# Two-layer transformer block, one core: three input projections of the mixers at another place in the order of steps

### What is the reference?

```python
for l in range(2):
    x = x + 0.5 * swiglu(rms_norm(x, ...), ...)
    h = rms_norm(x, mix_norm[l])
    pa, pb, pc, pd = jnp.split(h @ w_in[l], IN_SPLITS, axis=-1)   # 768, 416, 768, 512 columns
    ya = neighbourhood_mixer(pa, ...)    # A: 4 heads, q k v
    yb = mla_mixer(pb, ...)              # B: latent, expanded to q k v
    yc = diff_mixer(pc, ...)             # C: two softmaxes a head, w = p0 - lam * p1
    yd = gqa_mixer(pd, ...)              # D: rms norm of q and k, rotary, 4 q heads, 2 kv heads
    x = x + jnp.concatenate([ya, yb, yc, yd], axis=-1) @ w_out[l]
    x = x + 0.5 * swiglu(rms_norm(x, ...), ...)
    x = rms_norm(x, final_norm[l])
```

### What does the change do?

It moves steps in `ORDER`. Projection 9 stood after unit 3's softmax and now stands after unit 5's scores. Projection 8 stood after the square sums of A's output and now stands between the transposed probabilities and the value product of unit 5. Projection 7 is now the only one left between units 3 and 4. With them move three steps of group D: its square sums from ahead of unit 4's scores to behind unit 7's, its preparation from behind unit 5's scores to behind unit 7's softmax, and its turn from behind unit 7's scores to between the value products of units 6 and 7. The weight slots follow the order of the steps.

```diff
-         ("score", 3), ("soft", 2), ("soft", 3), ("proj", 9), ("prep", "B"), ("proj", 7), ("probs", 2),
-         ("norm", "yA"), ("proj", 8), ("probs", 3), ("pv", 2), ("turn", "B"), ("pv", 3), ("norm", "D"),
-         ("score", 4), ("score", 5), ("prep", "D"), ("soft", 4), ("probs", 4), ("pv", 4), ("soft", 5),
-         ("probs", 5), ("pv", 5), ("score", 6), ("score", 7), ("turn", "D"), ("soft", 6), ("soft", 7),
-         ("probs", 6), ("prep", "yA"), ("norm", "yB"), ("probs", 7), ("pv", 6), ("pv", 7), ("norm", "yC"),
+         ("score", 3), ("soft", 2), ("soft", 3), ("prep", "B"), ("proj", 7), ("probs", 2),
+         ("norm", "yA"), ("probs", 3), ("pv", 2), ("turn", "B"), ("pv", 3), ("score", 4), ("score", 5),
+         ("proj", 9), ("soft", 4), ("probs", 4), ("pv", 4), ("soft", 5), ("probs", 5), ("proj", 8), ("pv", 5),
+         ("score", 6), ("score", 7), ("norm", "D"), ("soft", 6), ("soft", 7), ("prep", "D"),
+         ("probs", 6), ("prep", "yA"), ("norm", "yB"), ("probs", 7), ("pv", 6), ("turn", "D"), ("pv", 7), ("norm", "yC"),
```

### What does the profiler show before the change?

The page is one execution under the profiler, slowest core; times in us unless marked ns, Lnnn a source line. Parts: engine busy times, 40 slices in busy tenths (PEclk is TensorE's granted clock), DMA queues, the critical chain, the costliest instruction groups (busy, mean ns, idle before and its releaser), DMA issues.

```text
span 1423.6 us, 22830 instructions
## 1 busy us (share of the span) xinstructions
PE 1315.9 (92%) x9318; PEld 1225.8 (86%) x9318; DVE 789.9 (55%) x887; ACT 648.8 (46%) x890; POOL 76.3 (5%) x68
## 2 busy tenths in 40 slices
PE   5999989987899999699998898789999969999997
PEld 4999979976699999599997897669999969999996
DVE  4555564875545555555455578554555543456655
ACT  5434345744543333533334475444333344466643
POOL 1200011200000000000000120000000000000000
PEclk9999998975899999799999898589999979999999
DMA  8876563320355565355556342034656545534452
GB/s 264 220 202 200 183 210 108 119 90 0 119 153 202 182 201 181 120 193 183 188 195 210 99 128 90 0 119 151 203 179 203 180 141 176 176 107 134 151 176 104
DMA packets 169876, 222.03 MB, mean 156 GB/s; under 512 B 5648, under 2 KB 152720, under 8 KB 169680
## 3 DMA queue, kind: packets, MB, share of 16 engines
q1 hardware_dynamic: 165040, 211.37, 46.4%
q10 hardware_dynamic: 2688, 7.24, 1.4%
q0 software_dynamic: 2080, 2.48, 1.2%
HBM read 219.97 MB, written 3.42 MB: 157 GB/s over the span
## 4 chain that ended last, share of the span: by engine, by line
PE 81%; DVE 9%; ACT 5%; issue 3%; DMA 1%; POOL 0%; POOLq 0%; SPq 0%; ACTq 0%; DVEq 0%
PE pj L416 18%; PE pj L420 17%; PE pj L419 17%; PE acc L416 7%; PE acc L419 7%; PE acc L420 7%; PE acc L525 3%; PE acc L505 2%; ACT w_hi L768 2%; DVE w_lo L1060 1%; ACT probs L867 1%; PE tr L517 1%; PE tr L403 1%; DVE probs L1277 1%; DVE hT_lo L1071 1%
## 5 line engine op out<-in xcount | busy, mean ns | idle before, releaser
L1060 DVE TENSOR_TENSOR w_lo<-raw,w_hi 128x2048 fp32r<-128x2048 f32 (+2 forms) x207 | 458.4, 2215 | 375.8 <-ACT w_hi L768 374.3
L768 ACT ACTIVATE w_hi<-raw 128x2048 fp32r<-128x2048 f32 (+2 forms) x207 | 383.3, 1852 | 323.2 <-PE pj L416 292.7
L416 PE MATMUL pj<-hT_hi,w_hi 128*128 128x256 f32 x1696 | 476.4, 281 | 1.2 <-DVE w_lo L1060 1.2
L419 PE MATMUL pj<-hT_lo,w_hi 128*128 128x256 f32 x1696 | 474.4, 280 | 0.0
L420 PE MATMUL pj<-hT_hi,w_lo 128*128 128x256 f32 x1696 | 474.2, 280 | 0.0
L416 PEld LDWEIGHTS pj<-hT_hi,w_hi 128*128 128x128 f32 x1696 | 322.7, 190 | 7.4 <-issue 4.0
L419 PEld LDWEIGHTS pj<-hT_lo,w_hi 128*128 128x128 f32 x1696 | 322.7, 190 | 1.5
L420 PEld LDWEIGHTS pj<-hT_hi,w_lo 128*128 128x128 f32 x1696 | 324.0, 191 | 0.0
L416 PE MATMUL pj<-w_hi,hT_hi 128*128 128x256 f32 (+1 forms) x496 | 145.8, 294 | 14.6 <-DVE hT_lo L1071 13.9
L419 PE MATMUL pj<-w_lo,hT_hi 128*128 128x256 f32 (+1 forms) x496 | 143.6, 290 | 0.0
L420 PE MATMUL pj<-w_hi,hT_lo 128*128 128x256 f32 (+1 forms) x496 | 143.5, 289 | 0.0
(11 more groups left out here) (164 smaller groups left out, 1362.3 us busy)
## 6 DMA issues: line engine op xcount, KB each, us to landing
raw<-in_w_in SPq DMA_DIRECT2D x47, 1024.0 KB, 5.4
raw<-in_ffn_w_gate SPq DMA_DIRECT2D x44, 1024.0 KB, 5.4
raw<-in_ffn_w_up SPq DMA_DIRECT2D x44, 1024.0 KB, 5.5
raw<-in_ffn_w_down SPq DMA_DIRECT2D x44, 1024.0 KB, 4.8
raw<-in_w_out SPq DMA_DIRECT2D x12, 1024.0 KB, 4.9
raw<-in_w_proj_a SPq DMA_DIRECT2D x4, 512.0 KB, 3.4
raw<-in_w_proj_b SPq DMA_DIRECT2D x4, 512.0 KB, 3.8
raw<-in_w_proj_c SPq DMA_DIRECT2D x4, 512.0 KB, 3.4
```

Of the source, the lines that this page charges most:

```text
L416: ins = pe.matmul(out, lhs[0], rhs[0], start=first, stop=False, **kw)
L419: pe.matmul(out, lhs[0], rhs[1], start=False, stop=False, **kw)
L768: act.activation(w_hi[r % RING][:, 0:w], raw[r % RING][:, 0:w], ACT.Copy).then_inc(hi_set, 1)
L1060: dve.tensor_tensor(w_lo[r % RING][:, 0:w], raw[r % RING][:, 0:w], w_hi[r % RING][:, 0:w].bitcast(F32), ALU.subtract).then_inc(lo_set, 1)
```

### How long did it take before?

| | before |
|---|---|
| time, median of 3 runs (lowest to highest) | 1408.56 us (1408.4 to 1414.32) |
| span of the profiled execution | 1423.6 us |
| PE busy, share of the span | 1315.9 us, 92% |
| DVE busy | 789.9 us, 55% |
| ACT busy | 648.8 us, 46% |
| chain that ended last, by engine | PE 81%, DVE 9%, ACT 5%, issue 3% |
| PE busy per 4 us, 276 to 296 us | 4.00, 4.00, 3.99, 3.67, 4.00 |
| PE busy per 4 us, 324 to 332 us | 0.52, 1.11 |
| PE granted clock per 4 us, 312 to 324 us | 0.50, 0.50, 0.50 |

### What did the forecast say?

The mixer was taken as bound by a chain alternating VectorE and TensorE. Per layer 6.4 + 2.5 - 0.5 = 8.4 us lost, upper case 17 for two layers, taken as 14: 1422 us, range 1411 to 1430.

### What happened to the run time?

The kernel now needs 1.7% more time.

| | before | change |
|---|---|---|
| time, median | 1408.48 us | 1434.67 us |
| lowest to highest of 4 runs | 1407.56 to 1414.32 | 1429.12 to 1442.93 |
| ratio, 95% interval | | 1.0166 [1.0121, 1.0211] |
| span of the profiled execution | 1423.6 us | 1431.6 us |
| PE busy | 1315.9 us | 1299.6 us |

The change made the kernel slower, by 1.2 to 2.1% in this series. The work is the same; the order is worse. Of the three projections only two, 9 and 8, stand at another place; projection 7 stays between units 3 and 4. Executions of one and the same kernel spread, before from 1403.66 to 1424.60 us in a later series (one more, at 1426.13, counts as slow and is left out where executions are pooled), and the profiled execution of before lay near the upper end; so the spans of two single profiles (8 us apart) must not be subtracted, and stages are compared instead.

A forecast was written before the change was run, and what follows sets the result against it.

The forecast's parts named there:

- Square sums cost 2.5 us: Units 6 and 7: group D's square sums, moved there, wait for ScalarE's exponentials, about 2.5 us lost per layer.
- From unit 7's softmax to unit 8's scores 11.6 us instead of 5.2: Unit 8's scores wait for group D's preparation 6.8, turn D 2.1, value product 1.7, A's output turn 1.0: 6.4 us more.
- The old place gains about 2 us: Ahead of unit 4's scores: turn B begins about 2.3 us earlier, but TensorE's clock falls earlier; gain about 2.
- At unit 6's scores the kernel stands about 0.5 ahead: Units 4 and 5: two projections cost 11.4 us, old waits and sooner clock recovery pay about 10; about 0.5 ahead.
- 14 instead of 17: Both layers: upper case 17 us lost, taken as 14 because a clock that stays up in part would return some.
- The other side: Moved projections keep full clock through units 4 and 5, gaining some 12 us per layer, about 1402 us; faster 0.08.

### Why the direction was right and the size too small

The main cause is as forecast: **VectorE's work for group D was moved from a place where VectorE had slack into the chain of units 6 and 7.** From unit 6's scores to unit 8's the mixer takes 25.9 us after the change, 17.5 to 17.8 before, in each of the two layers: 16.4 us of the loss. With these steps moved late alone, and the projections where they were, the kernel took 1434.74 us against 1415.55, and this stretch 26.5 to 26.9 us. With group D's gains and rotation left out of the changed kernel the stretch fell by 5.2 and 5.4 us, and 5.2 us of VectorE's work were left out. In the old place the work had cost nothing, as the second layer shows, where the granted clock was 0.88 with it and without: units 4 and 5 took 14.20 us with it and 14.19 when it was moved late alone.

The forecast summed 8.4 us per layer: 8.9 lost behind unit 6's scores, 0.5 gained ahead of them. It then took 14 us for both layers instead of 17. Point by point:

- *Square sums cost 2.5 us between unit 7's maxima and unit 6's softmax.* About right: 3.2 us (326.3 to 329.48), with 1.97 of it the wait for ScalarE.
- *From unit 7's softmax to unit 8's scores 11.6 us instead of 5.2.* About right: 334.09 to 345.21 is 11.1, so 5.9 more instead of 6.4. 3.2 and 5.9, less 1.0 that unit 6's faster scores give back (1.73 us, 2.74 before), make 8.1; measured were 8.1 to 8.4 a layer, where 8.9 had been summed.
- *The old place gains about 2 us, since turn B can begin earlier but the clock falls.* Right: unit 2's to unit 4's scores went from 26.1 to 23.3 and 23.7, and the clock fell to half (0.50) ahead of turn B, which took 3.71 us for its 16 transposes.
- *At unit 6's scores the kernel stands about 0.5 ahead in each layer, since waits and a clock that recovers sooner pay 10 of the 11.4 us that the two projections cost among units 4 and 5.* This is the step that failed. They paid about 7.8: averaged over two profiles of each kernel, units 4 and 5 take 42.3 us for both layers instead of 35.2, 7.1 more, while the old place gives back 5.2. So the kernel stands 1.9 us behind for both layers, not 1.0 ahead. The rows behind this price were all of the first layer, where these units took 19.9 us at a mean granted clock of 0.59. In the second layer they took 16.3 us at 0.73 and in another execution 14.2 at 0.88, and there little was left for the clock to pay; after the change they take 21.0 to 21.3 at 1.00 in both layers. The waits that the projections fill were short: 2.37 and 0.83 us before, 0.88 and none after.
- *14 instead of 17, as a clock that stays up in part would return some.* This failed too. The clock had been counted already in the 10 us above. It did stay up through units 4 and 5 (1.00), but behind unit 6's scores TensorE waited 10.77 us for VectorE and was granted 0.50 from then until unit 8's scores. All it returned there was the 1.0 us at unit 6's scores.
- *The other side, 12 us gained per layer if the clock stays at full.* The condition came true, 1.00 in both layers of both profiles, and the gain did not. The most that the clock was seen to be worth there is 5.7 us (19.9 at 0.59, 14.2 at 0.88), and the projections' own time was larger.

Sum by the traces, both layers, from unit 2's to unit 8's scores: 141.1 us in two profiles of the change, 124.0 and 121.6 before, so 17.1 to 19.5 us or 1.2 to 1.4%. That lies within both measured intervals, 1.0166 [1.0121, 1.0211] and, from a second timing of the change, 1.0125 [1.0077, 1.0173]. Whole mixers, from one scaling by the rms norm to the next, differ by 10.5 to 18.7 us (359.4 and 356.3 against 345.9 and 340.7), as the stretch behind unit 8's scores ran from 40.5 to 45.1 us in these four traces.

The first medians are 26 us apart, some 8 more than the 18 of the traces, and that part of the miss lies in no term of the forecast. Much of it is the first median of the kernel before, 1408.48 us from four executions. Later series of that kernel had medians of 1415.55, 1413.27 and 1415.84. All its executions pooled, 45 of them, have a median of 1413.8 us, the ten of the change 1432.2: 18 us apart. Outside the stretch from unit 2's to unit 8's scores no profile of the change is longer than one of before (1290.5 and 1287.6 us against 1299.6 and 1290.9).

The runs of parts fit less well in size. With group D late alone the stretch from unit 2's to unit 8's scores grew by 15 us in both layers together and the time by about 22; with projection 9 moved behind unit 5's scores, and group D's square sums and preparation behind it, by 7 and 13. In each of those two profiles one feed-forward stage ran some 4 us longer, which may be part of it; single profiles can't settle that.

On the clock the Trainium skill says, in "TensorE: Matmul & The Clock Gate", section "HAM oscillation — how this bites in real kernels", that a wait for a DMA between blocks of matmuls can drop the array to the lower clock, so that the next block starts slow. The traces agree for waits on VectorE: 0.50 behind the waits of 4.97 and 10.77 us. What they add is that filling such waits can cost more than it returns: with the projections among units 4 and 5 the clock was 1.00, and the stretch still took 21.0 to 21.3 us, as TensorE was then busy for 20.4 of 21.3 us.

### What carries over to other kernels?

Before a step is moved to fill an idle engine, look at everything that must follow it: here two projections carried a normalisation and a rotation on another engine from a place with slack into a stretch that waits for that engine. Fill a hole only with as much as the hole's waits add up to; 11.4 us of products do not fit into waits of 3.2. And take the price of a stretch from every place where it runs and from more than one execution: one stretch, partly at half clock, differed by up to 5.7 us between the two layers of one kernel and by 2.1 us between two executions.

### What did the runs show of the hardware that was not expected?

The clock's steps can fall at other places in another execution of the same kernel. Units 4 and 5 of the second layer took 16.34 us at a mean granted clock of 0.73 in one execution of before and 14.20 at 0.88 in another; in the first layer both took 19.9 at 0.59.

Full granted clock is not one pace. In the profile of before, both stretches below are feed-forward loops with a granted clock of 1.00 and no wait of TensorE. The first, from 430 to 530 us, by line (busy us, mean ns of one):

```profile
L416 PE MATMUL pj<-hT_hi,w_hi 128*128 128x256 f32 x196 | 54.2, 276 | 0.0
```

and the second, from 650 to 750 us:

```profile
L416 PE MATMUL pj<-hT_hi,w_hi 128*128 128x256 f32 x192 | 54.0, 281 | 0.0
```

Fewer matmuls in the same time: the second stage took 199.5 us (from one scaling by the rms norm to the next), the same stage 195.0 in the other profile of before. Four of the seven profiles have a stage of the slower kind, each at one of three places, and neither profile of the change has one. The slower pace need not end with its stage: with group D late alone it ran on into the next stage (281 ns from 605 to 620 us, 276 from 625 to 700, the granted clock 1.00 in both). What decides it was not tried.
